# A decoder step on one core: x, cached keys, index keys, spatial weights and condition arrive transposed, and x is modulated in place

### What does this kernel compute?

```python
mod = (silu(c) @ w_ada + b_ada)[:, None, :]
shift1, scale1, gate1, shift2, scale2, gate2 = split(mod, 6)
h = x * (1 + scale1) + shift1
au, av, q, k, v, qi, ki, wi = split(h @ w_in, IN_SPLITS)
# A: spatial gate in chunks of 128 tokens
s = einsum('hts,bcshd->bcthd', tril(w_spatial), vg) + b_spatial
a_out = gelu(au) * s
# B: an indexer picks keys, attention over those alone
score = einsum('bths,bth->bts', relu(einsum('bthd,bsd->bths', qi, ki_all)), wi)
sel = top_k(score, topk)          # for samples, ki_all and keys are cached pages + 4 new rows
b_out = attend(q, ks[sel], vs[sel])
x = layer_norm(ALPHA * x + gate1 * (concat(a_out, b_out) @ w_out))
x = layer_norm(ALPHA * x + gate2 * hier_moe(x * (1 + scale2) + shift2))
```

### Which lines change?

The host hands over `x`, the condition, the cached keys and index keys, and the spatial weights with the contraction axis first. The loads write `x` straight into `mixT` (pieces of 128 elements for each partition and each block of 128 columns), where ScalarE and VectorE modulate it in place. All nine tiles of x are loaded ahead of the input projection's weights. The cached keys are used by the score matmuls straight from the pages. The mask of the spatial weights is turned too.

```diff
-        x_nat = at_room("x_nat", 10368, [P, 2, D])
-        wsp = at_room("wsp", S1, [P, AH, P])
-        cnat = at_room("cnat", S1 + 4 * KB, [1 + SEQS, D])
+        cond = at_room("cond", S1 + 4 * KB, [P, DC, 1 + SEQS])
-        k_pg = at_room("k_pg", S0, [P, SEQS * NPG, KVH * HD])
-        ki_pg = at_room("ki_pg", S0 + 32 * KB, [P, SEQS * NPG, HD])
+        k_pg = at_room("k_pg", S0, [P, SEQS * NPG, 2, PAGE])
+        ki_pg = [at_room(f"ki_pg{i}", o, [HD, SEQS * NPG // 2, PAGE]) for i, o in enumerate((10368, S0 + 32 * KB))]
...
+            def load_x(sp, t):
+                src = a["x_prompt_t"][t] if t < TILES else a["x_sample_t"]
+                sp.dma_start(mixT[:, :, t * P:t * P + rows(t)], src).then_inc(s_x[t], 16)
...
-                    sp.dma_start(cnat[0:1, :], a["c_prompt"]).then_inc(s_c, 16)
-                    sp.dma_start(cnat[1:1 + SEQS, :], a["c_sample"]).then_inc(s_c, 16)
+                    sp.dma_start(cond[:, :, :], a["cond_t"]).then_inc(s_c, 16)
+                    sp.dma_start(ada_a[0][:, :, :], w_ada[:, 0:2, 0:2048]).then_inc(s_ada[0], 16)
                     sp.dma_start(const[:, :], a["table"]).then_inc(s_const, 16)
...
-                    for i in range(4):
+                    for i in range(1, 4):
                         sp.dma_start(ada_a[i][:, :, :], w_ada[:, 2 * i:2 * i + 2, 0:2048]).then_inc(s_ada[i], 16)
-                    sp.dma_start(x_nat[:, 0, :], x_tile[0]).then_inc(s_x[0], 16)
+                    load_x(sp, 0)
                     sp.dma_start(w_idx[:, :, :], w_in[:, :, IDX_AT:IDX_AT + IDX_W]).then_inc(s_widx, 16)
-                    sp.dma_start(x_nat[:, 1, :], x_tile[1]).then_inc(s_x[1], 16)
-                    sp.dma_start(wsp[:, :, :], a["w_spatial"][0].rearrange("h t s -> t h s")).then_inc(s_sp, 16)
+                    load_x(sp, 1)
+                    load_x(sp, 2)
+                    sp.dma_start(wspT[:, :, :], a["w_spatial_t"].rearrange("h s t -> s h t")).then_inc(s_sp, 16)
...
+                    for t in range(3, TILES + 1):
+                        load_x(sp, t)
...
                     sp.wait_ge(s_adamm, 1)
                     for t in range(2, TILES + 1):
-                        sp.wait_ge(s_trf, tr_done(("h", t - 2, 1)))
-                        sp.dma_start(x_nat[0:rows(t), t % 2, :], x_tile[t]).then_inc(s_x[t % 2], 16)
                         if t - 2 < 4:
                             n0 = GROUPS[t - 2][1]
                             sp.dma_start(w_sb[:, :, n0:n0 + 512], w_in[:, :, n0:n0 + 512]).then_inc(s_win[t - 2], 16)
...
-                        if kind == "h":
-                            r = rows(t)
-                            pe.wait_ge(s_x[t % 2], 16 * (t // 2 + 1))
-                            for j in range(2):
-                                fill(("h", t, j), [(P * k, x_nat[0:r, t % 2, (4 * j + k) * P:(4 * j + k + 1) * P]) for k in range(4)])
...
-                                n = TRN[("h", t, 0)]
-                                act.wait_ge(s_trf, n + 1)
+                                act.wait_ge(s_x[t], 16)
                                 for k in range(4):
-                                    last = s.activation(mixT[:, k, t * P:(t + 1) * P], bank[n % 2][:, k * P:(k + 1) * P], ACT.Identity,
-                                                        bias=modT[:, k, 0:1], scale=modT[:, k, 64:65])
+                                    h = mixT[:, k, t * P:(t + 1) * P]
+                                    last = s.activation(h, h, ACT.Identity, bias=modT[:, k, 0:1], scale=modT[:, k, 64:65])
...
+                    def scores():
...
+                            for half in range(2):
+                                f = dict(start=(half == 0), stop=(half == 1))
+                                for g in range(4):
...
+                                    past = ki_pg[m // 16][:, m % 16:m % 16 + NPG, :] if kind == "ki" else k_pg[:, m:m + NPG, j, :]
+                                    nc.tensor.matmul(out[mine, :], sel[:, s, :], past, **f)
...
-                    for n in range(1, 15):
-                        keys_fill(n)
                     pe.wait_ge(c_sel, 8)
-                    scores(0)
-                    for n in range(15, 25):
-                        keys_fill(n)
-                    scores(1)
+                    scores()
```

More of the change, by code:

```diff
@@ L91, in constants @@
     blk = np.zeros((P, NS))
-    blk[:NS] = (p[:NS, None] // DSEQ == p[None, :NS] // DSEQ) & (p[:NS, None] >= p[None, :NS])
+    blk[:NS] = (p[:NS, None] // DSEQ == p[None, :NS] // DSEQ) & (p[:NS, None] <= p[None, :NS])
     later = p[None, :] > p[:, None]
@@ L105, in constants @@
         "newneg": newer * NEG_INADM,
-        "tril": p[:, None] >= p[None],
-        "blktril": blk,
+        "triu": p[:, None] <= p[None],
+        "blktriu": blk,
         "own": own,
@@ L280, in step_kernel @@
             s_silu = stage_sem("s_silu")
+            s_hA = stage_sem("s_hA")
+            s_hD = stage_sem("s_hD")
             s_ada = [stage_sem(f"s_ada{i}") for i in range(4)]
@@ L290, in step_kernel @@
             s_tril = stage_sem("s_tril")
-            s_x = [stage_sem(f"s_x{i}") for i in range(2)]
+            s_x = [stage_sem(f"s_x{i}") for i in range(TILES + 1)]
             s_trf = stage_sem("s_trf")
@@ L389, in step_kernel @@
             ORDER += [("pv", NPAIR // 2 - 1, 0), ("pv", NPAIR // 2 - 1, 1)]
-            TR = [("c", 0, 0), ("mod", 0, 0)]
+            TR = [("mod", 0, 0)]
             BTR = []
@@ L394, in step_kernel @@
             for kind, t, i in ORDER:
-                if kind == "h":
-                    TR += [("h", t, 0), ("h", t, 1)]
-                elif kind in ("post", "kpost", "aT", "sp", "spbd"):
+                if kind in ("post", "kpost", "aT"):
                     TR.append((kind, t, i))
@@ L448, in _ @@
-                    sp.dma_start(bsp[:, :], a["b_spatial"][0].rearrange("h t -> t h"),
-                                 allow_slow_non_contiguous=True).then_inc(s_sp, 16)
+                                     a["w_spatial_t"][:, 0:DSEQ, 0:DSEQ].rearrange("h s t -> s h t")).then_inc(s_sp, 16)
+                        sp.dma_start(bsp_s[s * DSEQ:(s + 1) * DSEQ, :], a["b_spatial_t"][0:DSEQ, :]).then_inc(s_sp, 16)
+                    sp.dma_start(bsp[:, :], a["b_spatial_t"]).then_inc(s_sp, 16)
+                    for t in range(3, TILES + 1):
+                        load_x(sp, t)
@@ L450, in _ @@
+                    sp.dma_start(aln_g[:, :], a["a_ln_g"][0].rearrange("h d -> (h d)").partition_broadcast(P)).then_inc(s_aln, 16)
+                    sp.dma_start(aln_b[:, :], a["a_ln_b"][0].rearrange("h d -> (h d)").partition_broadcast(P)).then_inc(s_aln, 16)
                     sp.wait_ge(s_adamm, 1)
                     for t in range(2, TILES + 1):
-                        sp.wait_ge(s_trf, tr_done(("h", t - 2, 1)))
-                        sp.dma_start(x_nat[0:rows(t), t % 2, :], x_tile[t]).then_inc(s_x[t % 2], 16)
@@ L496, in _ @@
                     sp.wait_ge(s_rotq, TILES + 1)
[L497 to L500, removed]
+                    for half in range(2):
+                        with sp.Fori(0, SEQS * NPG // 2) as i:
+                            at0 = i + half * (SEQS * NPG // 2)
+                            page = sp.value_load(pt[0:1, bass.ds(at0, 1)], min_val=0, max_val=a["cache_v"].shape[1] - 1)
+                            sp.dma_start(ki_pg[half][:, bass.ds(i, 1), :], a["cache_kidx_t"][bass.ds(page, 1), :, :].rearrange("n d p -> d n p")).then_inc(c_pg[0], 16)
+                            sp.dma_start(k_pg[:, bass.ds(at0, 1), :, :], a["cache_k_t"][bass.ds(page, 1), :, :, :].rearrange("n p j s -> p n j s")).then_inc(c_pg[1], 16)
                 @block.gpsimd
@@ L632, in fill_b @@
                         last.then_inc(b_trf, 1)
-                    pe.wait_ge(s_const, 16)
                     pe.wait_ge(s_silu, 1)
-                    fill(("c", 0, 0), [(16 * i, cnat[:, i * P:(i + 1) * P]) for i in range(DC)])
-                    pe.wait_ge(s_tre[0], 1)
                     for i in range(4):
@@ L644, in _ @@
                     last.then_inc(s_adamm, 1)
+                    pe.wait_ge(s_const, 16)
                     pe.wait_ge(s_modn, 2)
@@ L648, in _ @@
                     for kind, t, i in ORDER:
[L649 to L654 removed]
+                        if kind == "idx":
                             r, n = rows(t), MMN[("idx", t, 0)]
@@ L657, in _ @@
                                 pe.wait_ge(s_widx, 16)
-                            for j in range(2):
-                                m = TRN[("h", t, j)]
-                                pe.wait_ge(s_tre[m % 2], m // 2 + 1)
+                            if t < TILES:
+                                pe.wait_ge(s_hA, t + 1)
+                            pe.wait_ge(s_hD, t + 1)
                             if n >= 2:
@@ L689, in _ @@
                             last.then_inc(s_idxp, 1)
[L690 to L695, removed]
                         elif kind == "grp":
@@ L716, in _ @@
```

(111 more changed lines are left out.)

26 lines of the change are left out of this document (3 added, 23 removed).

### Where does the old version spend its time?

The page is one execution under the profiler, slowest core; times in us unless marked ns, Lnnn a source line. Parts: engine busy times, 40 slices in busy tenths (PEclk is TensorE's granted clock), DMA queues, the critical chain, the costliest instruction groups (busy, mean ns, idle before and its releaser), DMA issues. The chain is left out here.

```text
span 1341.8 us, 20134 instructions
## 1 busy us (share of the span) xinstructions
PE 1214.3 (90%) x7349; PEld 579.7 (43%) x7349; DVE 737.5 (55%) x1712; ACT 302.8 (23%) x674; POOL 340.4 (25%) x523
## 2 busy tenths in 40 slices
PE   4888999999999998998983389999999999999956
PEld 1653444444445666444542343344333334343422
DVE  0253887889716563689888624334344343433319
ACT  0433455542137665200110000000000000000015
POOL 0213755556940000233222011111111111111103
PEclk8899999999989999999996589999999999999978
DMA  9821222222202203534321999999999999999985
GB/s 360 304 69 38 75 74 82 87 73 71 71 13 75 80 5 104 168 123 139 97 67 60 403 404 417 413 397 378 391 418 417 415 417 416 415 415 414 414 336 212
DMA packets 94049, 312.88 MB, mean 233 GB/s; under 512 B 18832, under 2 KB 39516, under 8 KB 73436
## 3 DMA queue, kind: packets, MB, share of 16 engines
q1 hardware_dynamic: 84540, 277.11, 53.5%
q10 hardware_dynamic: 2304, 16.78, 3.7%
q0 software_dynamic: 7104, 17.67, 3.4%
HBM read 290.30 MB, written 27.42 MB: 237 GB/s over the span
## 5 line engine op out<-in xcount | busy, mean ns | idle before, releaser
L2000 PE MATMUL psum<-wgu,xgT 128*32 128x256 f32 (+1 forms) x2592 | 322.6, 470 | 1.7 <-DVE xgT L2222 1.4
L709 PE MATMUL psum<-w_sb,mixT 128*128 128x512 f32 x512 | 227.0, 596 | 0.0
L2000 PEld LDWEIGHTS psum<-wgu,xgT 128*32 128x32 f32 (+1 forms) x2592 | 123.4, 122 | 193.3 <-issue 154.4
L2010 PE MATMUL psum<-wd,hidT 128*32 128x256 f32 (+1 forms) x1296 | 166.3, 469 | 0.9 <-DMA wd<-in_w_down_dram 0.9
L2277 DVE TENSOR_TENSOR hid<-silu,psum 128x256 f32<-128x256 f32 (+1 forms) x57 | 20.8, 365 | 256.9 <-ACT silu L2191 256.9
L709 PEld LDWEIGHTS psum<-w_sb,mixT 128*128 128x128 f32 x512 | 94.7, 190 | 120.6 <-issue 107.9
L2075 POOL DMA_INDIRECT ys_dram<-yy,rowidx x57 | 56.4, 990 | 326.7 <-DVE yy L2245 318.3
L2191 ACT ACTIVATE silu<-psum 128x256 f32<-128x256 f32 (+1 forms) x57 | 19.3, 338 | 492.7 <-PE psum L2000 492.7
L1519 PE MATMUL psum<-w_o,mixT 128*128 128x512 f32 x256 | 116.1, 608 | 1.1 <-PEq L1194 1.1
L1011 DVE TENSOR_SCALAR_CACHE_REDUCE above<-bias,cand 128x384 int8<-128x384 f32 (+3 forms) x128 | 108.3, 846 | 4.6
L2010 PEld LDWEIGHTS psum<-wd,hidT 128*32 128x32 f32 (+1 forms) x1296 | 59.1, 121 | 90.3 <-issue 73.0
(11 more groups left out here) (399 smaller groups left out, 1521.8 us busy)
## 6 DMA issues: line engine op xcount, KB each, us to landing
wgu<-in_w_gate_dram SPq DMA_DIRECT2D x64, 1024.0 KB, 20.7
wgu<-in_w_up_dram SPq DMA_DIRECT2D x64, 1024.0 KB, 23.4
wd<-in_w_down_dram SPq DMA_DIRECT2D x64, 1024.0 KB, 19.9
ada_b<-in_w_ada_dram ACTq DMA_DIRECT2D x16, 1024.0 KB, 4.9
ada_a<-in_w_ada_dram SPq DMA_DIRECT2D x4, 2048.0 KB, 16.1
w_sb<-in_w_in_dram SPq DMA_DIRECT2D x4, 2048.0 KB, 10.0
y<-ys_dram SPq DMA_DIRECT2D x8, 1024.0 KB, 7.1
x_nat<-in_x_prompt_dram SPq DMA_DIRECT2D x8, 512.0 KB, 5.3
```

What stands on the lines that cost most here:

```text
L709: last = nc.tensor.matmul(bank[2 + n % 2], mixT[:, k, t * P:(t + 1) * P], w_sb[:, k, n0:n0 + 512], start=(k == 0), stop=(k == DC - 1))
L2000: last = nc.tensor.matmul(out[m * j:m * j + m, 0:8 * m], xT[:, k, at:at + m], cols[:, j, :, :, :], start=(k == 0), stop=(k == DC - 1))
L2010: last = nc.tensor.matmul(out[m * j:m * j + m, 0:w], hidT[:, t, k, 0:m], wd[b][:, k, w * j:w * j + w], start=(k == 0), stop=(k == KD - 1))
```

### How fast was the old version?

| | |
|---|---|
| median of 3 runs | 1344.74 us (1342.92 to 1344.97) |
| span of the profiled execution | 1341.8 us |
| TensorE matmul busy | 1214.3 us, 90% |
| VectorE busy | 737.5 us, 55% |
| ScalarE busy | 302.8 us, 23% |
| GpSimd busy | 340.4 us, 25% |
| moved by DMA | 312.88 MB, mean 233 GB/s |
| packets under 512 B, under 2 KB, all | 18832, 39516, 94049 |

### What was expected?

The prediction took TensorE's path to bound the two changed stages and weight traffic the expert stage behind, which only starts earlier. 1344.7 less 14 (cached keys) and 10 (opening) gave 1320.7, so 1321 us expected, between 1312 and 1331.

### What happened to the run time?

Faster: a run takes 0.69% less time than it did.

The changed kernel takes 1333.42 us (median of 6 runs, 1329.18 to 1337.33), and the kernel before takes 1342.00 us (1339.72 to 1344.97, 6 runs). The ratio is 0.9931, with a 95% interval of 0.9908 to 0.9954: faster by 0.7%. The forecast was 1321 us.

A forecast was written before the change was run, and what follows sets the result against it.

The forecast's parts named there:

- the cached keys: Stage of cached keys: 22.8 us become about 7.6, 15.2 us saved, less 1 us for output weights still arriving: 14 us.
- the opening: Start of the kernel: about 2 us saved ahead of the first index matmuls, 8 us in their loop, together 10 us.
- That everything behind the first tiles moves up: After the changed stages: everything behind should move up nearly unchanged, so the savings of 14 and 10 us count whole.
- the loop waits for VectorE's sums and gains nothing: Opening's loop from about 80 us: it waits for VectorE's score sums, so the change gains nothing there.
- The wait for the selection matrices: Stage of cached keys: the scores wait for the selection matrices, put at 1.5 us after the first key transpose at 524.33.
- The scores: Stage of cached keys: one half of the scores takes 3.03 us, so both halves, left behind the selection matrices, take 6.1 us.
- The next stage: Stage after the cached keys: starts while output weights, taking up to 13.2 us to land, still arrive; 1 us taken off.
- The strongest way to the other side: Opening: x in 512-byte pieces arrives some 5 us late per tile, eight tiles cost 40 us, about 1371 us; slower 0.03.
- The sum: Whole kernel: 1344.7 less 14 for the cached keys and 10 for the opening gives 1320.7 us.

### Why was the prediction wrong?

**The cause in one sentence.** The kernel became 8.6 us faster through the cached keys alone (the kernel before with only that part took 1333.73 us, ratio 0.9923, where the entire change has 0.9931), while the opening gained nothing, because what it saved on TensorE went into a wait for a store and into matmuls at the lower clock: with those two mended the same kernel took 1318.57 us.

**That everything behind the first tiles moves up: this step failed.** The forecast took 10 us for the opening, 2 ahead of the first index matmuls and 8 in the loop behind. The first four tiles did gain 8.3 us of it: their index matmuls ended at 54.23 us, not 62.55. But the input projection began at 118.32 us, and before the change at 117.71. Two things stood between, and the forecast had neither.

- *The queue.* The change puts all tiles of x, two broadcast vectors and the first 2 MB of projection weights into SyncE's queue ahead of the store of tile 0's new index keys. The keys were ready at 42.9 us, the store was issued at 49.2 and landed at about 59.0. There are three such buffers, so tile 3 needs tile 0's; ScalarE idled 7.0 us and TensorE 5.5. In the kernel before, each load of x waited for the tile two earlier, which kept the queue short: the stores landed in 1.5 us in the median. With the stores moved to ScalarE's queue the loop, from the first index matmul to the input projection, took 74.2 us, where the changed kernel has 84.0 and the kernel before 80.3.
- *The clock.* The forecast said that from about 80 us the loop waits for VectorE's sums and gains nothing, that is, that taking the transposes out of these waits is worth nothing there. It costs. With them the granted clock was 1.00 from 70 to 95 us. Without them TensorE had 2.2 us of work in the 5 us from 75 us, the clock fell to 0.50 in the 5 us behind, which is 1.2 GHz instead of 2.4, and tile 6's index matmuls took 6.63 us instead of 4.63. These matmuls are on the path: filled with idle transposes, the same waits left the clock at 1.00 from 75 us to the end of the loop, which took 74.7 us. With just as many as the change had taken out there, the stretch from tile 4's scores to the projection took 34.2 us, as in the kernel before, instead of 39.6. Not every empty wait had this effect: with the stores moved, the clock stayed at 1.00 through the wait of 3.8 us ahead of tile 8's index matmuls.

The Trainium skill, page "TensorE: Matmul & The Clock Gate", section "What's actually happening", puts it so: "the default state is throttled, and activity releases the throttle." By that, work in a wait is not free to take away; the traces agree for tile 6 (granted 0.50 after the empty wait, 1.00 after the filled one), though not for each wait, as just said.

The two losses together are 14.7 us of loop (84.0 to 69.3), more than the 10 us forecast for the opening: the chance was larger than seen, and so was the cost.

**The cached keys: right in mechanism, the scores mis-sized.** Forecast 15.2 us less between the first transpose and the end of the scores, less 1 us for weights still on their way; measured 12.6 us for the stage (25.94 to 13.31). The wait for the selection matrices was as priced: the scores started 2.15 us after the stage's first work, and 2.3 follow from the forecast (1.5 us after the first transpose, which stood 0.8 us into the stage). The scores are the term that was mis-sized: they took 8.8 us (526.19 to 535.00), priced at 6.1 from rows of matmuls that came after some 20 us of transposes and a first half of scores. In the new stage they come after a barrier and a wait, at a granted clock of 0.50 from 526 to 532 us; the first three groups of eight took about 1.95 us each instead of about 1.09. That is 2.7 us more, and all that this part fell short by.

**The next stage: the right worry, the wrong transfer.** The forecast took 1 us off for the output weights. They came in time. But the stage before had become so short that the router weights, small pieces at the end of the same queue, were still moving when it ended at 537.4 us (their larger load was issued at 531.9 and took 11.8 us to land; in the kernel before the stage ended some 6 us after they had landed): two tiles of x and five vectors queued behind them, and VectorE waited 4.6 us for the last vector. With the router weights loaded after the vectors that wait was 1.0 us, and from the first output projection matmul to a late step of the routing it took 174.0 us instead of 177.5. The kernel before took 171.9 us. The trace puts most of these last 2 us on the lower clock again (the routing's matmuls of one tile took 3.07 us instead of 1.98), but no run tests that.

**The strongest way to the other side did not happen as put.** It was that x, in pieces of 512 bytes, would arrive too late at every tile. VectorE waited 8.5 us in all for x, early and off the path: TensorE's index matmuls ran without a gap through the first four tiles meanwhile, the last two 4.7 us apart. What came late was the store behind those loads.

**The sum.** From the traces: +0.6 us at the input projection, -12.6 us in the stage of the cached keys, +5.5 us up to that step of the routing, and nothing after it; together -6.5 us, which is the difference of the two profiled executions. The medians of the timed runs differ by 8.6 us.

### What carries over to other kernels?

When an engine's wait is filled by work that you take away, ask what the clock does in the empty wait, and price the matmuls behind it at both levels that the trace shows; here the stretch behind tile 4's scores took 39.6 us without the transposes, and 34.2 with as many put back. When loads are moved forward in a queue, list every small transfer behind them that frees a buffer. And when a stage is cut in half, the transfers it used to hide show up at the start of the next one.

### What did the runs show of the hardware?

- The same stores of new index keys (32 KB each, the last 8 KB), issued on ScalarE's queue instead of SyncE's, landed in 5.9 us at most, not 13.6 (median 3.3, not 4.6):

```profile
DMA to landing us min/median/max: 1.4/4.6/13.6
```

```profile
DMA to landing us min/median/max: 1.4/3.3/5.9
```

  The first row is from the view of the tile `idx_nat` of the changed kernel, the second from that of the kernel with the stores moved. The Trainium skill, page "DMA: Bandwidth & Descriptors", section "Issuing engines are not separate DMA queues", says that transfers issued by several engines run on the same 16 DMA engines, and that issuing from more than one saves only the time of the issuing sequencer. Here it saved more: the times above run from issue to landing, and they fell when the small stores no longer stood behind megabytes of one queue; the measurement decides.
- Idle transposes by the identity held TensorE's granted clock at 1.00: 18 of them in 2.19 us, in each of three waits. Adding 54 of them took about 9 us off the loop (84.0 to 74.7).
- Eight idle transposes of 128 columns and eight of 32 in the same wait gave back the time of the kernel before, but not the same matmuls slow: tile 6 took 5.53 us and tile 7 4.63 us, where the kernel before has 4.63 and 5.76.
